# A new front for a hybrid Fourier and attention layer: DFT by folded rows, six key/value banks, units of four tiles

**Profile.** The page is one execution under the profiler, slowest core; times in us unless marked ns, Lnnn a source line. Parts: engine busy times, 40 slices in busy tenths (PEclk is TensorE's granted clock), DMA queues, the critical chain, the costliest instruction groups (busy, mean ns, idle before and its releaser), DMA issues.

```text
span 357.4 us, 4208 instructions; the slowest of 8 cores (339.2 to 357.4 us)
## 1 busy us (share of the span) xinstructions
PE 296.8 (83%) x1581; PEld 219.1 (61%) x1581; DVE 215.0 (60%) x329; ACT 149.0 (42%) x240; POOL 146.5 (41%) x95
## 2 busy tenths in 40 slices
PE   2436999653998987999998999897998898899990
PEld 1116997653997874478888987535545453555780
DVE  1028160578788867677656228878644964484755
ACT  1116822657566868264022236214423530634311
POOL 0023302566756330536053537533650780477000
PEclk9955999968799999888886888778888887799997
DMA  6999999994282947030099209704732000000003
GB/s 174 328 327 335 343 327 323 345 315 154 85 263 87 315 149 225 0 118 2 28 272 314 94 0 268 260 2 132 279 119 116 2 0 0 0 2 0 0 0 117
DMA packets 12406, 55.60 MB, mean 156 GB/s; under 512 B 1083, under 2 KB 1507, under 8 KB 11236
## 3 DMA queue, kind: packets, MB, share of 16 engines
q1 hardware_dynamic: 11348, 51.16, 44.3%
q0 software_dynamic: 1040, 4.19, 3.9%
HBM read 54.30 MB, written 1.05 MB: 155 GB/s over the span
## 4 chain that ended last, share of the span: by engine, by line
PE 56%; DVE 13%; DMA 9%; issue 8%; ACT 8%; SPq 3%; POOL 1%; DVEq 0%; POOLq 0%; ACTq 0%
PE bank_pair L1405 10%; DMA xf<-in_x_fold 7%; PE bank_pair L1120 5%; PE bank_pair L1392 5%; PE bank_pair L971 5%; PE bank_pair L945 5%; PE bank_pair L1393 4%; PE bank_pair L78 4%; PE bank_pair L80 4%; PE bank_pair L79 4%; DVE gate_acc L1087 2%; ACT square L412 2%; DMA w_gate<-in_w_mod 2%; PE bank_pair L889 2%; PE bank_pair L918 2%
## 5 line engine op out<-in xcount | busy, mean ns | idle before, releaser
L1228 ACT ACTIVATE prob<-bank_pair 128x1024 f32<-128x1024 f32 x36 | 36.8, 1026 | 70.9 <-PE bank_pair L1393 70.8
L1127 DVE TENSOR_REDUCE chunk_max<-bank_pair 128x1 f32<-128x512 f32 (+1 forms) x80 | 49.3, 636 | 24.7 <-PE bank_pair L1120 22.3
L1182 POOL TENSOR_TENSOR prob_sum<-prob_sum,prob 128x1024 f32<-128x1024 f32 x20 | 49.5, 2473 | 16.2 <-ACT prob L1228 8.8
L78 PE MATMUL bank_pair<-w_kv_hi,xt_hi 128*128 128x256 f32 x128 | 38.7, 302 | 9.8 <-DVE w_kv_lo L609 6.5
L1120 PE MATMUL bank_pair<-keys,q_hilo 128*128 128x512 f32 (+1 forms) x80 | 36.2, 459 | 7.6 <-DVE chunk_max L1127 7.5
L343 POOL TENSOR_TENSOR xt_lo<-xt,xt_hi 128x1024 fp32r<-128x1024 f32 x8 | 20.5, 2568 | 51.9 <-ACT xt_hi L405 51.9
L1405 PE MATMUL bank_pair<-prob,v 128*64 128x512 f32 x144 | 38.0, 679 | 0.0
L79 PE MATMUL bank_pair<-w_kv_lo,xt_hi 128*128 128x256 f32 x128 | 37.9, 296 | 0.0
L80 PE MATMUL bank_pair<-w_kv_hi,xt_lo 128*128 128x256 f32 x128 | 37.7, 295 | 0.0
L1392 PE MATMUL bank_pair<-q_hilo,keys 128*128 128x512 f32 x72 | 33.6, 467 | 3.9 <-DVE q_negm L1149 3.9
L362 POOL TENSOR_TENSOR w_lo<-w_raw,w_hi 128x1024 fp32r<-128x1024 f32 x8 | 19.2, 2405 | 37.7 <-ACT w_hi L486 37.7
(11 more groups left out here) (174 smaller groups left out, 649.5 us busy)
## 6 DMA issues: line engine op xcount, KB each, us to landing
xf<-in_x_fold SPq DMA_DIRECT2D x5, 2048.0 KB, 15.2
xt<-in_x_t SPq DMA_DIRECT2D x18, 512.0 KB, 18.2
w_mod<-in_w_mod SPq DMA_DIRECT2D x8, 1024.0 KB, 19.2
w_raw<-in_w_gates SPq DMA_DIRECT2D x8, 512.0 KB, 6.4
w_gate<-in_w_mod SPq DMA_DIRECT2D x8, 512.0 KB, 7.0
w_o_hi<-in_w_o POOLq DMA_DIRECT2D x1, 4096.0 KB, 17.5
w_o<-in_w_o SPq DMA_DIRECT2D x2, 2048.0 KB, 9.9
w_q<-in_w_query SPq DMA_DIRECT2D x1, 2048.0 KB, 10.5
```

Of the source, the lines that this page charges most:

```text
L78: pe.matmul(out, lhs_hi, rhs_hi, start=first, stop=False)
L1127: nc.vector.reduce_max(k.chunk_max[:, qt, kc:kc + 1], max_bank(k, b, u)[:, 0:MAX_CHUNKS[kc]], X_AXIS).then_inc(s.max_free, 1)
L1182: return tensor.tensor_tensor(k.prob_sum[:], before, k.prob[(b * PAIRS + n) % PROBS][:], ALU.add)
L1228: nc.scalar.activation(k.prob[J % PROBS][:], score_out(J)[:], ACT.Exp).then_inc(s.exp, 1)
```

**Starting point.**

| what | value |
|---|---|
| time, median of 3 runs (range) | 361.19 us (360.97 to 361.68) |
| profiled execution: its time, span of its slowest core | 359.47 us, 357.4 us |
| spans of the 8 cores | 339.2 to 357.4 us |
| mean granted TensorE clock of the cores | 0.851 to 0.938 |
| PE, PEld busy | 296.8 us (83%), 219.1 us (61%) |
| DVE, ACT, POOL busy | 215.0 us (60%), 149.0 us (42%), 146.5 us (41%) |
| first score matmul of the attention | 210.8 us |
| moved by DMA | 55.60 MB, mean 156 GB/s |

**Task.**

```python
def reference(x, c, ctx, c_ctx, norm_g, w_mod, b_mod, w_in, q_g, k_g, w_f, w_o, final_g):
    cos, sin = axial_rope_tables(rows)
    shift, scale, gate = modulation(c, w_mod[l], b_mod[l])          # silu(c) @ w_mod + b_mod
    h = rmsnorm(x, norm_g[l]) * (1 + scale[:, None]) + shift[:, None]
    hc = rmsnorm(ctx, norm_g[l]) * (1 + scale_c) + shift_c
    pc_kv = hc @ w_in[l][:, K0:GA0]
    p = h @ w_in[l]
    q = apply_axial_rope(rmsnorm(split_heads(p[..., Q0:K0], N_Q_HEADS), q_g[l]), cos, sin)
    k = apply_axial_rope(rmsnorm(split_heads(p[..., K0:V0], N_KV_HEADS), k_g[l]), cos, sin)
    attn = blocked_gqa(q, concatenate([k, k_ctx]), concatenate([v, v_ctx]))
    # fourier_mix: real part of fft2 over (positions, 128 channels) of each group, then @ w_f
    y = concatenate([attn * silu(ga), fourier_mix(fu, w_f) * silu(gf)])
    return rmsnorm(x + gate[:, None] * (y @ w_o), final_g)
```

**Change tried.** The position DFT is made in another way. Before, quarters of the sequence were folded to even and odd sums and four tiles of them were multiplied with cosine and sine rows, summed in PSUM. Now pairs of tiles eight apart are added with a sign, and eight such folds are added up on VectorE with factors per core into two tiles of rows; two matmuls of 258 columns for each of the eight chunks of channels then give cosine and sine parts at once. They stand behind the gate rows 0 to 5, where the DFT stood between key/value products before. Keys and values go to six PSUM banks in turn, and their normalisation and rotation take units of four tiles. Loads are issued in another order, the rows of the own tokens third, six gate rows stand ahead of the Fourier projection, and buffers have other places. The gate accumulation of VectorE that stood inside the first attention block stands ahead of it. The structure of the attention blocks is as before.

```diff
-TABLE = P + 3 + 2 + XC
-ROWS = 3 * GROUPS
+FOLDS = 2 * FT
+TABLE = P + 1 + 2 + 2 * FOLDS + XC
 GATES = 2 * GROUPS
-RING = 5
+ROWS = GATES + GROUPS
+EARLY_GATES = 6
+RING = 4
+KV_BANKS = 6
+ROW_ORDER = (0, 1, FT, 2, 3)
+KEY_ORDER = (0, 1, 2, FT, 3)
+UNITS = len(KEY_ORDER)
+XT_ON_DVE = (1, 3, 5, 7, 9, 13)
...
+        for j in range(4):
+            load_mod(j, 1)
+        sp.dma_start(k.w_kv[:], d["w_kv"]).then_inc(s.w_kv, 16)
+        load_xt(0)
+        load_xt(1)
         sp.dma_start(k.gain_rows[:], d["gains"]).then_inc(s.gain_in, 16)
         sp.dma_start(k.chan[:], d["chan"]).then_inc(s.fourier_in, 16)
         sp.dma_start(k.wf[:], d["w_channel"]).then_inc(s.fourier_in, 16)
...
+        load_xt(2)
+        load_xt(3)
+        sp.wait_ge(s.mod_row, 1)
+        load_mod(4, 0)
+        load_mod(5, 0)
+        load_xt(4)
+        load_xt(5)
+        load_mod(6, 0)
+        load_mod(7, 0)
+        for i in range(6, 10):
             load_xt(i)
...
+        load_rows(0)
+        load_xt(10)
+        load_xt(11)
+        sp.wait_ge(s.m, 2)
+        load_rows(1)
+        load_rope(0, ROPE_SPLIT, s.rope)
+        load_xt(12)
+        load_xt(13)
+        sp.wait_ge(s.acc, 2)
+        load_rows(2)
+        for i in range(14, KT):
             load_xt(i)
...
+        sp.wait_ge(s.acc, 6)
+        load_rows(3)
         load_rope(ROPE_SPLIT, KT, s.rope_late)
...
         sp.wait_ge(s.kv, CTX_G)
         sp.dma_start(k.w_q[:], d["w_query"]).then_inc(s.w_q, 16)
...
+        sp.wait_ge(s.x_tr, KD // 2)
+        load_rows(4)
+        load_gate(0)
+        load_gate(1)
+        sp.dma_start(k.coef[:], d["coef"]).then_inc(s.coef, 16)
+        sp.wait_ge(s.acc, 10)
+        load_gate(2)
+        sp.wait_ge(s.q_proj, OT)
+        for n in range(3, GATES):
+            load_gate(n)
+        sp.wait_ge(s.acc, 14)
         sp.dma_start(k.w_f[:], d["w_fourier"]).then_inc(s.w_f, 16)
...
+        sp.wait_ge(s.gate_zero, 1)
+        sp.wait_ge(s.k_tr, UNITS)
+        sp.dma_start(k.gate_acc[0:1, :], d["b_mod"][0:1, 2 * D:3 * D]).then_inc(s.gate_bias, 16)
+        for c in range(KD):
+            load_mod_gate(c)
...
+        def fold_add(t):
+
+            x = rows_in(t)
+            for a in range(2):
+                fold = 2 * t + a
+                if fold == 0:
+                    continue
+                dve.wait_ge(s.fold_p, fold + 1)
+                for part in range(2):
+                    factor = k.fold[:, part * FOLDS + fold:part * FOLDS + fold + 1]
+                    out = k.folded[:, part, :]
+                    if fold == 1 and part == 1:
+                        nc.vector.tensor_scalar(out, x[:, a, :], factor, None, ALU.mult).then_inc(s.acc, 1)
+                        continue
+                    before = x[:, 0, :] if fold == 1 else out
+                    if fold > 1:
+                        dve.wait_ge(s.acc, 2 * (fold - 1) + part - 1)
+                    nc.vector.scalar_tensor_tensor(out, x[:, a, :], factor, before, ALU.mult, ALU.add).then_inc(s.acc, 1)
...
+            for g in unit_groups(t):
+                dve.wait_ge(s.kv, g + 1)
+                for e in range(2):
+                    last = nc.vector.scalar_tensor_tensor(k.kv[:, 2 * (g % 2) + e, :], kv_tile(g)[:, e, :],
+                                                          tile_rstd(2 * g + e), k.bias_bc[:, 0 if t == FT else 1, :],
+                                                          ALU.mult, ALU.add)
+                last.then_inc(s.evac, 1)
...
+            elif g >= KV_BANKS:
+                pe.wait_ge(s.evac, g - KV_BANKS + 1)
...
-        def dft(t, chunks):
-
-            if chunks[0] == 0:
-                pe.wait_ge(s.eo, 2 * t + 2)
-            if t == 0 and chunks[0] == 0:
-                pe.wait_ge(s.coef, 32)
-            even, odd = k.xf[t % 2][:, 2, :], k.xf[t % 2][:, 3, :]
-            for c in chunks:
-                cols = slice(c * P, (c + 1) * P)
-                nc.tensor.matmul(cos_out(c), even[:, cols], k.coef_c[:, t, :], start=(t == 0 and c % 3 == 0),
-                                 stop=(t == FT - 1 and (c % 3 == 2 or c == KD - 1)))
-                if t == 0:
-                    nc.tensor.matmul(cos_out(c), odd[:, cols], k.coef_c[:, FT, :], start=False, stop=False)
-                last = nc.tensor.matmul(sin_out(c), odd[:, cols], k.coef_s[:, t, :], start=(t == 0 and c % 4 == 0),
-                                        stop=(t == FT - 1 and c % 4 == 3))
-            if chunks[-1] == KD - 1:
-                last.then_inc(s.dft, 1)
+        def dft(c):
+
+            if c == 0:
+                pe.wait_ge(s.acc, 14)
+                pe.wait_ge(s.coef, 16)
+                pe.wait_ge(s.k_lo, UNITS)
+                pe.wait_ge(s.q_lo, 2 * OT)
+            elif c >= 3:
+                pe.wait_ge(s.z, c - 2)
+            for part in range(2):
+                last = nc.tensor.matmul(z_ps(c), k.folded[:, part, c * P:(c + 1) * P], k.coef[:, part, :], start=(part == 0),
+                                        stop=(part == 1))
+            last.then_inc(s.dft, 1)
...
-        pe.wait_ge(s.fourier_in, 32)
-        for i in range(2):
-            nc.tensor.matmul(bank[i], k.chan[:, i, :], k.wf[:].rearrange("p g c -> p (g c)"), start=True,
-                             stop=True).then_inc(s.m, 1)
         pe.wait_ge(s.cond, 1)
         pe.wait_ge(s.vec_c, 1)
         mod_rows(1)
         mod_columns(1)
         keys_values(0)
+        pe.wait_ge(s.fourier_in, 32)
+        for i in range(2):
+            nc.tensor.matmul(m_ps[i], k.chan[:, i, :], k.wf[:].rearrange("p g c -> p (g c)"), start=True,
+                             stop=True).then_inc(s.m, 1)
         keys_values(1)
         keys_values(2)
-        dft(0, range(5))
         mod_rows(0)
-        dft(0, range(5, 6))
+        key_value_tile(3, 0)
         mod_columns(0)
-        dft(0, range(6, 7))
+        key_value_tile(3, 1).then_inc(s.kv, 1)
         bias_rows()
-        dft(0, range(7, KD))
+        key_value_tile(4, 0)
         bias_broadcast()
-        for g in range(3, CTX_G):
-            keys_values(g)
-            if g in (4, 6):
-                dft(g // 2 - 1, range(KD))
-            key_transpose(g - 3)
+        key_value_tile(4, 1).then_inc(s.kv, 1)
+        keys_values(5)
+        keys_values(6)
+        key_transpose(0)
+        keys_values(7)
+        key_transpose(1)
+        for u in range(KD // 2):
+            own_transpose(u)
         keys_values(CTX_G)
-        dft(FT - 1, range(KD))
-        key_transpose(CTX_G - 3)
-        own_transpose(0)
-        own_transpose(1)
-        key_transpose(CTX_G - 2)
-        own_transpose(2)
-        own_transpose(3)
         queries(0)
-        key_transpose(CTX_G - 1)
+        key_transpose(2)
         queries(1)
-        key_transpose(CTX_G)
+        key_transpose(FT)
+        gate_in(0)
         query_transpose(0)
         query_transpose(1)
-        fourier_in(0)
-        fourier_in(1, range(2))
+        gate_in(1)
+        gate_in(2)
+        key_transpose(3)
         query_transpose(2)
         query_transpose(3)
-        fourier_in(2, range(2, 6))
-        fourier_in(3, range(6, 10))
-        gate_rows(nc, k, s, pe, 4, range(10, 13))
-        gate_rows(nc, k, s, pe, 5, range(13, 16))
-        gate_rows(nc, k, s, pe, 6, range(16, MAX_USES))
-        gate_rows(nc, k, s, pe, 7)
+        gate_in(3)
+        gate_in(4, range(0, 4))
+        gate_in(5, range(4, 8))
+        for c in range(KD):
+            dft(c)
+            if c % 2:
+                max_scores(nc, k, s, pe, 0, 8 + c // 2)
+        fourier_in(0, range(12, 15))
+        fourier_in(1, range(15, 18))
+        fourier_in(2, range(18, 20))
+        fourier_in(3)
         channel_mix()
-        gate_rows(nc, k, s, pe, 8)
+        gate_in(6)
         max_broadcast(nc, k, s, pe, 0)
-        for j in range(9, ROWS):
-            gate_rows(nc, k, s, pe, j)
-
-
-def proj_out(k, j):
-    return k.bank[(6, 2, 3)[j % 3]]
+        gate_in(7)
...
+        xt_low(9)
+        token_mean(0)
+        evacuate(0)
+        fold_pairs(0)
+        head_sums(0)
+        fold_add(0)
+        token_mean(1)
+        key_rotate(0)
+        xt_low(13)
+        evacuate(1)
+        fold_pairs(1)
+        head_sums(1)
+        fold_add(1)
+        token_mean(FT)
+        key_rotate(1)
+        key_low(0)
+        token_mean(2)
+        key_low(1)
+        own_low()
+        evacuate(2)
+        fold_pairs(2)
+        head_sums(2)
+        key_rotate(2)
+        fold_add(2)
+        evacuate(FT)
+        head_sums(FT)
+        token_mean(3)
         query_sums(0)
+        key_low(2)
+        key_rotate(FT)
         query_rotate(0)
+        evacuate(3)
+        head_sums(3)
+        key_low(FT)
+        fold_pairs(3)
         query_sums(1)
-        key_low(CTX_G)
-        for u in range(2):
-            query_low(u)
+        key_rotate(3)
+        query_low(0)
+        query_low(1)
         query_rotate(1)
-        for u in range(2):
+        fold_add(3)
```

(102 more changed lines are left out.)

692 lines of the change are left out of this document (298 added, 394 removed).

**Predicted.** The prediction placed the change in the front, ahead of the first attention scores at 211 us, with no single engine full there. Its terms, 9 + 10 + 2 + 2 - 3 - 3 = 17 us, took 361.2 to about 344 us, range 332 to 356.

**After the run.** Change in run time: +4.0%.

| | before | after |
|---|---|---|
| time, median (range), 4 runs each on one chip | 361.08 us (360.84 to 361.68) | 375.25 us (374.73 to 377.33) |
| ratio, 95% interval | | 1.0401 (1.0349 to 1.0453) |
| profiled execution, span of its slowest core | 359.47 us, 357.4 us | 375.01 us, 373.0 us |
| spans of the cores | 339.2 to 357.4 us | 370.9 to 373.0 us |
| first score matmul | 210.8 us | 236.4 us |

The change made the kernel slower by 14.2 us.

What follows compares the result with a forecast made beforehand.

Steps and rivals of the forecast that it cites:

- The DFT saves 8 to 9 us of PE work: Front, ahead of the attention: 144 DFT matmuls become 32 of 258 columns, some 18 us becoming 9.5; counted as 9 us gained.
- Six banks take 10 of the 18.5 us of PE idle time out of the key/value stage: Key/value stage: DFT and its wait for DVE leave, products run without waiting for evacuation; 10 us of PE idle time go.
- Two us from an earlier start: Start of the front: key/value weights begin with fewer transfers before them; 2 us gained.
- Two us from gate rows moved: Gate work placed early, ahead of the attention; 2 us gained.
- Three us lost on VectorE: DVE in the front: 8 fold sums fewer, 15 accumulations at 1.28 us more, late gate rows before attention; 3 us lost.
- Three us lost to a lower clock, as PE gets denser: PE in the front: a denser PE may be granted less clock, 0.78 in the last stretch before; 3 us lost.
- The strongest way to the other side: DVE queues fold accumulation and rotations; late last fold holds PE 25 us before DFT and maxima: about 366 us; slower: chance 0.11.

**Why the prediction was wrong.**

The forecast was 344 us, 17 us faster; the time was 375.25 us, 14.2 us slower. **Main cause**: the new front's key chain (squares of rows, means, evacuation, squares, sums and root of the heads, rotation, transposes) runs late and serially through the engines' lists, and the first attention scores come at 236.4 instead of 210.8 us. The largest piece is an order of work: own tokens take the third of the row loads, and ScalarE's list holds the squares of key unit 2 behind the own tokens' output, which waits for PE. VectorE stood 16.9 us for them. With those squares and that unit's evacuation moved ahead, and nothing removed, the first scores came 10.1 us earlier and the ratio to the kernel before was 1.017 (one execution), where the unchanged new kernel had 1.052 (1.048 to 1.057) on another chip. On that other chip the same move, with the last key transposes moved as well, took 360.0 us against 372.7 us unmoved, 12.7 us less. The second piece is VectorE's fold accumulation: with 12 of its instructions cut to two columns, the first scores came 7.1 us earlier and the ratio was 1.025. With both, 1.0085 (1.0048 to 1.0122) was left, so the two overlap in part.

Point by point:

- *The DFT saves 8 to 9 us of PE work.* The size held by the records: 32 of them took 9.1 us where I had estimated 18 us for the old ones. Yet PE's busy time from 60 us to the first scores fell by 1.9 us only (130.0 to 128.1). In part the rest of its work took longer: the same 384 key/value matmuls took means of 304 to 316 ns instead of 295 to 302 ns, with a granted clock of 0.82 instead of 0.89 from 60 to 120 us, and from 120 to 180 us it was 0.67 instead of 0.88. PE's idle time rose by 27.5 us beside it. That the saved work bought nothing is an inference from this; it was not tried by itself.
- *Six banks take 10 of the 18.5 us of PE idle time out of the key/value stage.* **This is the step that failed.** From 30 to 60 us PE indeed ran without a pause (30.0 us busy of 30.0). But from 60 to 140 us, where the 18.5 us had been counted, it idled for 29.1 us: 10.6 us more, not 10 less. A bank frees the product from its evacuation, not the evacuation from what it needs. Evacuation waits for the row statistics, and those for a row load, and the row buffer for the sums or transposes of the rows in it. In the code, units of four tiles have one buffer for every step where pairs had two for some, so unit 2 can't start while unit 1 is in the middle. I counted waits of PE that the change removes, and did not follow the last key unit through ACT, DVE and POOL to the maxima.
- *Two us from an earlier start.* Right: the first key/value product began at 27.7 instead of 30.1 us.
- *Two us from gate rows moved.* About right in its place: the first attention block was 3.2 us shorter, of which PE's idle time made 1.6 us and its busy time, at a slightly higher clock, the rest. What the same rows cost ahead of the attention was not measured by itself.
- *Three us lost on VectorE.* Mis-sized. Its busy time from 60 us to the first scores rose from 98.9 to 111.1 us, and the accumulation alone was worth 7.1 us of the start of the attention. I counted 15 accumulations; there are 14, and they took 19.0 us in place of fold sums of 10.2 us. The eight pairings of folds, which I took as unchanged, rose from 9.9 to 14.3 us.
- *Three us lost to a lower clock, as PE gets denser.* The clock was lower, but not where PE was dense: it stood at 0.67 from 120 to 180 us, where PE was busy for 35.5 of 60 us, and where PE was dense, from 180 us to the first scores, it was 0.77 and had been 0.78 before. In the third attention block the slowest core had 1.00 instead of 0.81 and took 3.0 us less, as core 6 of the kernel before did already (26.5 us at 1.00). What the low clock in the front cost by itself was not tried; part of it lay in time in which PE would have waited anyway.
- *The strongest way to the other side.* I named it: VectorE's list so full that PE stands 25 us before the DFT and the maxima, 366 us. PE's added idle time of 27.5 us was close to that, and I gave all slower outcomes a chance of 0.11. But before the DFT itself PE did not wait (0.0 us); it stood earlier, for tiles 14 and 15, for rotated keys and for the gate weights. It ended at 375 us and not 366 because I set the PE savings against it, which the longer front didn't return. And VectorE was not full: from 102 to 119 us it was busy for 0.25 us. So the size was near by luck and the reason was another.

Moving work by PE's longest wait did not help. With the conversions of tiles 14 and 15 put ahead of unit 1's normalisation, PE's 9.9 us wait went, waits for rotated keys rose from 6.9 to 17.7 us, and the ratio was 1.051; together with the early squares it was 1.045, 10 us worse than the early squares alone. GpSimd is a link of the same chain: unit 1's step on it came 11 us later. Putting the last key transposes ahead of two gate rows gave nothing beyond the early squares (1.0166 against 1.017).

What stays open: some 9 us between the front with both pieces taken out and the kernel before (first scores at 220.3 and 210.8 us on the slowest cores). Units of one buffer, row loads that wait for the folds and the transposes, and VectorE and GpSimd slowing each other all lie there; none was taken out by itself. Nor were the early squares tried without the early evacuation.

**What to carry to other kernels.**

Before you credit a front with saved TensorE time, take the last product that the next stage needs (here the last key unit) and follow it through every engine's list, with each wait's own source: a saving on an engine that waits in that stage may come to nothing, as here, where 9 us less DFT work went with 27.5 us more waiting. More output banks help only until the next thing that the evacuation itself waits for. When a tiny instruction has the largest idle time before it (26.8 us before 165 ns means), look at what stands in front of its releaser in that engine's list; moving that item, and the evacuation behind it, was worth more (3.4%) than taking 15 us of work out (2.6%). Before you compare the start of a stage between two profiles, see that the cores compared had a like clock: the cores of one execution of the kernel before differed by 10.7 us in it.

**What the runs showed of the hardware.**

VectorE and GpSimd slowed each other. In the kernel before, all 8 fold pairings took 1.273 to 1.280 us; in the kernel after the same instruction on the same shape took 1.265 to 3.425 us. Two pairings, 4.83 us together, and the two halves of a rotation lie on top of GpSimd's conversions in the kernel after, as the two engines' orders show, first VectorE and then GpSimd:

```profile
67.39 4.83 DVE L700 SCALAR_TENSOR_TENSOR xf<-xf,rstd 128x1024 f32<-128x1024 f32 x2 [0.47 <-ACT xf L478]
95.72 2.46 DVE L750 TENSOR_TENSOR k_rot<-k_n,k_sin 128x256 f32<-128x256 f32 x1
98.10 2.58 DVE L751 TENSOR_TENSOR k_rot<-k_n,k_sin 128x256 f32<-128x256 f32 x1
133.36 0.42 DVE L750 TENSOR_TENSOR k_rot<-k_n,k_sin 128x256 f32<-128x256 f32 x1
```

```profile
65.40 5.73 POOL L392 TENSOR_TENSOR xt_lo<-xt,xt_hi 128x1024 fp32r<-128x1024 f32 x2
95.07 5.33 POOL L392 TENSOR_TENSOR xt_lo<-xt,xt_hi 128x1024 fp32r<-128x1024 f32 x2
```

The half rotation took 0.42 us at 133.36 us, where GpSimd was idle from 131.3 to 135.8 us, and 2.46 us beside the conversions. GpSimd paid too: these conversions took 2.67 to 2.87 us each, and six of the eight in the kernel before 2.34 to 2.41 us; one of the other two, 3.16 us at 81.53 us, began while VectorE was at a pair of folds (79.97 to 82.44 us). The Trainium skill's page "SBUF — State Buffer", section "Who interferes with whom", says that a VectorE instruction with two SBUF inputs contends with a GpSimd instruction that reads SBUF; the trace agrees, with the 2.46 against 0.42 us above. So a step of a chain on one of these two engines can cost more when the other one works at the same time; what this cost the front as a whole was not measured.
